# Expert passes in a rotated order, and six projection units as rounded products

## What was changed

The order of the passes is rotated: up 0, up 1, down 0, up 2, down 1 and so on. After the loop come down of the last pass but one and down of the last pass. Chunks and buffers are numbered in that order, up chunks are loaded two at a time from pass 6 on instead of pass 3, the loads of the last passes go to other buffers, and the parameters of the last norm are loaded ahead of the last two passes' weights instead of behind them.

Projection unit 0 is computed by token blocks. Units 1 to 6 (`SPLIT`) are computed as three products of rounded operands (float32r): ScalarE copies weights and `hT` into a high part, VectorE subtracts for the low part. The splitting of the up bias moves from GpSimd to ScalarE (copies) and VectorE (subtractions). VectorE's first steps are also put in another order, so that token block 0 is ready earlier.

```diff
+    SPLIT = range(1, 7)
+        with nc.sbuf_tensor("ring_r", [P, CHUNKS, CW], F32R) as ring_r, \
+                nc.sbuf_tensor("wbuf_r", [P, WBUF // 2, 4096], F32R) as wbuf_r:
+            pass
...
+        def up_at(p, c):
+
+            return c if p == 0 else CHUNKS * p - DNC + c
+
+        def down_at(p, c):
+
+            return CHUNKS * (p + 1) + DNC + c
...
-            for n in range(BUFS, (FIXED + 1) * CHUNKS):
+            for n in range(BUFS, STATIC):
                 if joined(n):
                     if n % 2 == 0:
-                        sp.wait_ge(s["chunk_used"], n + 1 - BUFS + 1)
+                        sp.wait_ge(s["chunk_used"], used(n + 1 - BUFS))
                         load_two(sp, n)
...
+            sp.wait_ge(s["chunk_used"], used(down_at(FIXED - 2, DNC - 1)))
+            for i, v in enumerate((ln2_g, ln2_b)):
+                sp.dma_start(ln2p[:, i, :], v[0].partition_broadcast(P)).then_inc(s["ln2_in"], 16)
...
-            split(g.tensor_copy(bsplit16[0:3 * NE, :], braw))
-            split(g.tensor_tensor(braw, braw, bsplit16[0:3 * NE, :], ALU.subtract))
...
+            def high(u):
+
+                act.wait_ge(win_in[u % WBUF], 16 * (u // WBUF + 1))
+                if u - 4 in SPLIT:
+                    act.wait_ge(s["proj_done"], u - 4 + 1)
+                a.copy(w_high(u), w_raw(u)).then_inc(s["w_high_ready"], 1)
+
+            high(1)
+            for i in range(2):
+                for t in range(TT):
+                    job_is_read(act, ("hT", t, i))
+                a.copy(h_high[:, 4 * i:4 * i + 4, :], hT[:, 4 * i:4 * i + 4, :]).then_inc(s["h_high_ready"], 1)
+            for u in SPLIT[1:3]:
+                high(u)
...
+            for u in SPLIT[3:]:
+                high(u)
+            bias_part(slice(0, 3 * NE), 0)
             sig_gate(0)
             log_gate(0)
             probs(0)
+            bias_part(slice(NE, 2 * NE), 1)
+            bias_part(slice(2 * NE, 3 * NE), 1)
             sig_gate(1)
             probs_turned(0)
             probs(1)
+            bias_part(slice(2 * NE, 3 * NE), 2)
             log_gate(1)
...
+            def low(u):
+
+                dve.wait_ge(s["w_high_ready"], u - SPLIT[0] + 1)
+                v.tensor_tensor(w_low(u), w_raw(u), w_high(u).bitcast(F32), ALU.subtract).then_inc(s["w_low_ready"], 1)
...
             gates(0)
+            bias_rest(slice(0, 3 * NE), 1)
             scores(0)
             rescaled(0)
             shared(0)
             scores(1)
             gates(1)
+            bias_rest(slice(2 * NE, 3 * NE), 2)
             scores(2)
...
+                def rounded(outs, columns=True):
+
+                    high, low = (x.rearrange("p (k n) -> p k n", k=KT) for x in (w_high(u), w_low(u)))
+                    for i, (wp, hp) in enumerate(((high, h_high), (low, h_high), (high, h_low))):
...
+                        for k in range(KT):
+                            for out, wc, hc in outs:
+                                ops = (wp[:, k, wc], hp[:, k, hc])
+                                ins = mm(out, *(ops if columns else ops[::-1]), start=(i == 0 and k == 0),
+                                         stop=(i == 2 and k == KT - 1))
+                    return ins
...
+                if u == 0:
+                    for t in range(TT):
+                        ins = products([(proj_bank(name, c)[:, tiles[t]], tiles[c], tiles[t]) for c in range(2)])
...
+            def expert_pass(p):
+
+                down(p - 1)
+                gather_next(p)
+                act_turned(p)
+                gather_turned(p + 1)
+                put_back(p)
+                gates_turned(p)
+                hidden(p + 1)
...
+            down(last_pass - 1)
+            act_turned(last_pass)
+            put_back(last_pass)
+            gates_turned(last_pass)
+            down(last_pass, last=True)
             pe.wait_ge(s["y_ready"], npass + 1)
```

More of the change, by code:

```diff
@@ L134, in w_raw, with w_high, w_low @@
             return wbuf[:, u % WBUF // 2, u % 2 * 2048:(u % 2 + 1) * 2048]
+        halves_r = ring_r[:, :, :].rearrange("p c (a n) -> p (c a) n", a=2)
+        h_high, h_low = (halves_r[:, i, :].rearrange("p (k n) -> p k n", k=KT) for i in (10, 11))
+        def w_high(u):
+            return halves_r[:, 6 + (u - SPLIT[0]) % 4, :]
+        def w_low(u):
+            return wbuf_r[:, u % WBUF // 2, u % 2 * 2048:(u % 2 + 1) * 2048]
         tail_mem = sb("tail_mem", [P, 4 * NH * TOK + 2 * TT * D])
@@ L306, in buffer, with what, used @@
             return home[:, at * CW:(at + units) * CW]
+        def up_at(p, c):
+            return c if p == 0 else CHUNKS * p - DNC + c
+        def down_at(p, c):
+            return CHUNKS * (p + 1) + DNC + c
+        def what(n):
+            if n < UPC:
+                return 0, n
+            p, c = (n + DNC) // CHUNKS, (n + DNC) % CHUNKS
+            return (p, c) if c < UPC else (p - 1, c)
+        STATIC = down_at(FIXED - 1, DNC)
+        UP_HOME = [up_at(FIXED, c) % BUFS for c in range(UPC)]
+        DOWN_HOME = [down_at(FIXED - 1, c) % BUFS for c in range(DNC)]
+        LAST_HOME = [up_at(FIXED - 1, UPC - DNC + c) % BUFS for c in range(DNC)]
+        def used(n):
+            return n + 1 + DNC
         def joined(n):
-            return DOUBLE <= n < FIXED * CHUNKS and n % CHUNKS < UPC
+            p, c = what(n)
+            return FIRST_DOUBLE <= p < FIXED and c < UPC
         landed, seen = {}, [0] * BUFS
-        for n in range(FIXED * CHUNKS):
+        for n in range(STATIC):
             by = (n - n % 2 if joined(n) else n) % BUFS
@@ L391, in _ @@
                     load_chunk(sp, n)
             sp.wait_ge(s["plan_ready"], 3)
-            npass = sp.value_load(plan[0:1, NPASS:NPASS + 1], min_val=NE, max_val=NPASS - 1)
-            with sp.Fori(NE - 1, npass) as p:
-                e = sp.value_load(plan[0:1, bass.ds(p, 1)], min_val=0, max_val=NE - 1)
[L396 to L400, removed]
+            last_pass = sp.value_load(plan[0:1, NPASS + 1:NPASS + 2], min_val=NE - 1, max_val=NPASS - 2)
@@ new lines, in _ @@
+            sp.wait_ge(s["chunk_used"], used(down_at(FIXED - 2, DNC - 1)))
+            for i, v in enumerate((ln2_g, ln2_b)):
+                sp.dma_start(ln2p[:, i, :], v[0].partition_broadcast(P)).then_inc(s["ln2_in"], 16)
+            with sp.Fori(FIXED, last_pass) as p:
+                e = sp.value_load(plan[0:1, bass.ds(p + 1, 1)], min_val=0, max_val=NE - 1)
+                for c in range(UPC):
+                    sp.wait_ge(s["chunk_used"], p * CHUNKS + used(up_at(1, c)) - CHUNKS)
+                    sp.dma_start(buffer(UP_HOME[c]), source(e, c)).then_inc(chunk_in[UP_HOME[c]], 16)
+                e = sp.value_load(plan[0:1, bass.ds(p, 1)], min_val=0, max_val=NE - 1)
+                for c in range(DNC):
+                    sp.wait_ge(s["chunk_used"], p * CHUNKS + used(down_at(-1, c)))
+                    sp.dma_start(buffer(DOWN_HOME[c]), source(e, UPC + c)).then_inc(chunk_in[DOWN_HOME[c]], 16)
@@ new lines, in _ @@
+            e = sp.value_load(plan[0:1, bass.ds(last_pass, 1)], min_val=0, max_val=NE - 1)
+            sp.wait_ge(s["chunk_used"], used(up_at(FIXED - 1, UPC - 1)))
+            for c in range(DNC):
+                if c < DNC - 1:
+                    sp.dma_start(buffer(LAST_HOME[c]), source(e, UPC + c)).then_inc(chunk_in[LAST_HOME[c]], 16)
+                    continue
+                for i, there in enumerate((chunk_in[LAST_HOME[c]], s["last_in"])):
+                    w = slice(i * CW // 2, (i + 1) * CW // 2)
+                    sp.dma_start(buffer(LAST_HOME[c])[:, w], source(e, UPC + c)[:, w]).then_inc(there, 16)
@@ L556, in sig_out, with bias_part @@
                 a.activation(gz[:, t, :], proj_bank("zg", t)[:, :], ACT.Sigmoid).then_inc(s["zg_sig"], 1)
+            def bias_part(r, n):
+                if n == 0:
+                    act.wait_ge(s["braw_in"], 48)
+                else:
+                    act.wait_ge(s["bias_left"], n)
+                a.copy(bsplit16[r, :], braw[r, :]).then_inc(s["bup_split"], 1)
             unit_is_done(act, "qa")
@@ L624, in expert_pass, with summed, act_turned, gates_turned @@
                     a.activation(sig[:, w], glu[:, w], ACT.Sigmoid, scale=SIG_ALPHA).then_inc(s["sig_ready"], 1)
-                if last:
-                    preload(ACT.Sqrt)
+            def summed(used):
+                act.wait_ge(s["chunk_used"], used)
+                a.copy(ysb, bank[2][:, :]).then_inc(s["y_ready"], 1)
+            def act_turned(p):
+                act.wait_ge(s["actT_ps"], p + 1)
+                a.copy(actT, bank[3][:, :]).then_inc(s["actT_ready"], 1)
+            def gates_turned(p):
                 act.wait_ge(s["put_ps"], p + 2)
                 a.copy(putT[:, :], bank[2][:, 0:TOK]).then_inc(s["put_ready"], 1)
[L629 to L636, removed]
+            def expert_pass(p):
+                activated(p)
+                summed(p * CHUNKS + used(down_at(-1, DNC - 1)))
```

(135 more changed lines are left out.)

100 lines of the change are left out of this document (48 added, 52 removed).

## The computation

```python
h = layer_norm(x, emb_ln_g, emb_ln_b)
proj = h @ w_in                                   # 1024 -> 3328 columns, 13 units of 256
q_a, k_a, v_a, q_h, i_h, zf_fwd, zf_bwd, z_g = split(proj)
attn = windowed_gqa(q_a, k_a, v_a, sink)          # 8 heads of 64, 2 key-value heads, +-128 tokens
rec = hgrn2_bidirectional(q_h, i_h, zf_fwd, zf_bwd, z_g, lb, norm_g)
h = layer_norm(alpha * h + concat(attn, rec) @ w_out, ln1_g, ln1_b)
# top 4 of 32 experts, softmax over the chosen logits
for e in range(32):
    hid = h @ w_up[e] + b_up[e]                   # 1024 -> 2048
    x_glu, x_lin = minimum(hid[..., ::2], 7), clip(hid[..., 1::2], -7, 7)
    act = x_glu * sigmoid(1.702 * x_glu) * (x_lin + 1)
    out += gate[:, e] * (act @ w_down[e] + b_down[e])
h = layer_norm(alpha * h + out, ln2_g, ln2_b)
```

## Where the time went without the edit

| quantity | value |
|---|---|
| median of 3 runs | 1109.07 us (1108.33 to 1109.61) |
| the profiled execution | 1108.76 us, span 1107.0 us |
| TensorE busy | 1056.7 us (95%) |
| VectorE busy | 234.0 us (21%) |
| ScalarE busy | 174.1 us (16%) |
| GpSimd busy | 23.7 us (2%) |
| bytes moved | 428.31 MB, mean 387 GB/s |
| chain that ended last | PE 62%, DMA 35%, DVE 2%, ACT 1% |
| TensorE idle ahead of the up product, ended by its weights | 18.2 + 6.9 + 5.5 us |

### Profiler output for the unedited kernel

The page is one execution under the profiler, slowest core; times in us unless marked ns, Lnnn a source line. Parts: engine busy times, 40 slices in busy tenths (PEclk is TensorE's granted clock), DMA queues, the critical chain, the costliest instruction groups (busy, mean ns, idle before and its releaser), DMA issues.

```text
span 1107.0 us, 12497 instructions
## 1 busy us (share of the span) xinstructions
PE 1056.7 (95%) x5087; PEld 453.7 (41%) x5087; DVE 234.0 (21%) x650; ACT 174.1 (16%) x353; POOL 23.7 (2%) x31
## 2 busy tenths in 40 slices
PE   7999999999999999999999999899999999899995
PEld 6888656333333333333333333333333333333333
DVE  5186344111111111111111111111111111011114
ACT  2173211111111111111111111111111010011111
POOL 2500000000000000000000000000000000000000
PEclk8999999999999999999999999999999999999998
DMA  9733697989999999999999999999999999999993
GB/s 322 210 101 76 282 378 305 407 361 435 433 431 422 435 428 427 430 434 427 424 432 428 432 432 430 433 430 424 434 430 428 428 430 433 426 429 427 426 424 149
DMA packets 38734, 428.31 MB, mean 387 GB/s; under 512 B 4192, under 2 KB 17536, under 8 KB 20416
## 3 DMA queue, kind: packets, MB, share of 16 engines
q1 hardware_dynamic: 37152, 427.17, 92.4%
q10 hardware_dynamic: 1536, 0.43, 0.2%
HBM read 426.02 MB, written 1.05 MB: 386 GB/s over the span
## 4 chain that ended last, share of the span: by engine, by line
PE 62%; DMA 35%; DVE 2%; ACT 1%; issue 0%; DVEq 0%; ACTq 0%
PE bank L1326 21%; DMA ring<-in_w_up_dram 21%; PE bank L1387 14%; PE bank L1073 8%; DMA wbuf<-in_w_up_dram 7%; DMA tail_mem<-in_w_up_dram 7%; PE bank L1294 4%; PE bank L1279 4%; PE bank L1104 3%; PE bank L1287 1%; PE bank L1372 1%; PE bank L1361 1%; PE bank L1054 1%; PE bank L1337 0%; PE bank L1144 0%; PE bank L1177 0%
## 5 line engine op out<-in xcount | busy, mean ns | idle before, releaser
L1326 PE MATMUL bank<-ring,wbuf 128*64 128x512 f32 x1280 | 292.1, 605 | 18.2 <-DMA ring<-in_w_up_dram 18.2
L1326 PEld LDWEIGHTS bank<-ring,wbuf 128*64 128x64 f32 x1280 | 94.6, 139 | 199.6 <-issue 171.3
L1387 PE MATMUL bank<-ring,wbuf 128*64 128x512 f32 x640 | 141.7, 595 | 0.0
L624 ACT ACTIVATE wbuf<-wbuf 128x256 f32<-128x256 f32 x64 | 26.7, 416 | 509.4 <-DVE wbuf L998 509.4
L998 DVE TENSOR_SCALAR wbuf<-bank 128x256 f32<-128x256 f32 x64 | 26.9, 420 | 362.1 <-PE bank L1326 362.1
L1326 PE MATMUL bank<-wbuf 128*64 128x512 f32 x384 | 89.2, 613 | 6.9 <-DMA wbuf<-in_w_up_dram 6.9
L989 DVE TENSOR_SCALAR hT<-iota_s,hT 128x64 f32<-128x64 f32 x62 | 12.9, 252 | 390.0 <-PE bank L1326 390.0
L1326 PE MATMUL bank<-tail_mem,wbuf 128*64 128x512 f32 x384 | 87.5, 603 | 5.5 <-DMA tail_mem<-in_w_up_dram 5.5
L1387 PEld LDWEIGHTS bank<-ring,wbuf 128*64 128x64 f32 x640 | 44.6, 137 | 82.0 <-issue 79.5
L1294 PE MATMUL bank<-wbuf,putT 64*128 64x512 f32 x264 | 65.6, 615 | 0.7 <-ACT wbuf L636 0.7
L1073 PE MATMUL bank<-hT,wbuf 128*128 128x256 f32 x272 | 62.0, 390 | 2.4 <-ACT hT L492 2.4
(11 more groups left out here) (236 smaller groups left out, 685.4 us busy)
## 6 DMA issues: line engine op xcount, KB each, us to landing
ring<-in_w_up_dram SPq DMA_DIRECT2D x32, 4096.0 KB, 38.7
ring<-in_w_down_dram SPq DMA_DIRECT2D x38, 2048.0 KB, 38.8
tail_mem<-in_w_up_dram SPq DMA_DIRECT2D x11, 4096.0 KB, 37.0
wbuf<-in_w_up_dram SPq DMA_DIRECT2D x11, 4096.0 KB, 37.7
ring<-in_w_up_dram SPq DMA_DIRECT2D x14, 2048.0 KB, 17.7
wbuf<-in_w_down_dram SPq DMA_DIRECT2D x12, 2048.0 KB, 38.9
tail_mem<-in_w_down_dram SPq DMA_DIRECT2D x12, 2048.0 KB, 38.7
wbuf<-in_w_in_dram SPq DMA_DIRECT2D x13, 1024.0 KB, 9.7
```

The lines of the kernel that those rows point to most:

```text
L624: a.activation(sig[:, w], glu[:, w], ACT.Sigmoid, scale=SIG_ALPHA).then_inc(s["sig_ready"], 1)
L1326: ins = mm(bank[n][c * SLOTS:(c + 1) * SLOTS, :], xT[:, k, :], wk[:, o:o + 512], start=(k == 0), stop=(k == KT - 1))
L1387: ins = mm(bank[2][c * SLOTS:(c + 1) * SLOTS, :], actT[:, at:at + SLOTS], wk[:, a * D + c * 512:a * D + (c + 1) * 512], start=(i == 0 and ...
```

## A guess before measuring

TensorE's waits until about 160 us, then the weight stream at about 430 GB/s, were taken as bounds. -6 + 1.5 + 2.4 - 2, about -4 us, and a little more for a smoother stream, gave 1104.0 us, range 1096 to 1112.

## Measured

Change in run time: -0.44%.

The changed kernel takes 1103.83 us (median of 6 runs, 1102.51 to 1106.44) against 1108.75 us (6 runs, 1107.99 to 1109.61): ratio 0.9956, 95% interval 0.9945 to 0.9966. It is 4.9 us faster. The profiled execution is the fastest of the six, 1102.51 us with a span of 1100.7 us.

A forecast was written before the change was run, and what follows sets the result against it.

The forecast's parts named there:

- the front: Projection ahead of the experts: rounded units, first unit by token blocks, less new waits; net gain of 6 us.
- What bounds the kernel: TensorE's chain until about 160 us, weight stream after 200 us; an earlier stream start brings an earlier end.
- A unit of 16 products: Projection, exact products: 272 matmul instructions take 62.0 us, two per product, so about 7.0 us a unit.
- A rounded unit: Projection: three rounded passes instead of four make 5.3 us; six units save about 10 us.
- new waits of TensorE for the attention probabilities: Before the experts: added VectorE work eats TensorE's slacks of 3.0 and 1.4 us; 3 to 5 us of waits.
- The order of the first chunks: Start of the expert stage: rotation orders chunks a little worse for the stream, about 1.5 us more idle DMA.
- The norm parameters ahead of the weights: Weight stream: 1 MB of last-norm parameters now goes ahead of weights, costing 2.4 us at 430 GB/s.
- The tail: End of the kernel: only the down product stands behind the last weights; a win of about 2 us.
- a little more for a smoother stream: Expert stage, weight stream: a small further gain beyond about -4 us, leading to 1104.0 us.
- The strongest way to the other side: Projection: 128- or 256-column rounded products no faster per pass, three dearer than one exact; 1116 us or more; slower 0.17.

The follow-up runs named there:

- the new front alone: All of the change outside the expert stage, on the old order of passes, against the kernel before: 1105.96 us, ratio 0.9963.
- the rotation alone: Kernel before with rotated passes, their loads, up chunks joined from pass 6 and earlier last-norm parameters, old projection code: 1106.61 us, ratio 0.9974.

## Afterwards

### Why the prediction was right, and where its terms were not

The forecast was 1104.0 us, with 1096 to 1112 us around it, and faster at 0.67; 1103.83 us was measured. The total was near by luck: the front gave 3 us less than forecast, and the later joining of up chunks, which had hardly a place in the sum, gave 2.6 to 3.2 us by itself.

**What bounds the kernel: held, but for the last passes of the kernel before.** The prediction said that after 200 us the weight stream sets the time and that reordering passes saves nothing in the middle. The stream moves 430 GB/s between 800 and 1000 us in both kernels, and moving the 1 MB of norm parameters behind the last weights made the changed kernel 2.9 us faster (1100.90 us). In the kernel before the chain leaves the stream at 1019.47 us, and its last 88 us are work of the engines. That an earlier start of the experts brings the end forward by as much was not borne out: in the profile of the new front alone the start is 4.29 us earlier and the last down product 2.74 us.

**The front, forecast 6 us: too high.** With the new front alone the kernel took 1105.96 against 1108.93 us, 3.0 us faster. A unit of 16 products was put at about 7.0 us; the row it was taken from (62.0 us for 136 products) gives 7.3 us, but at full clock the timeline of the kernel before has 7.0 us (32 products in 13.98 us), so this slip did no harm. A rounded unit was put at 5.3 us and measured 5.9 us (0.122 us a product), and the unit of keys and values, whose value half is multiplied in blocks of 128 columns, became dearer, about 8 us against 7.2 us, since a rounded product of 128 columns costs nearly what one of 256 does. So six units took about 37.3 us instead of 42.2, 5 us less and not 10. That three rounded passes beat the exact product fits the Trainium skill (FP8 and Floating Point Precision, TensorE Precision Notes), by which a true FP32 product takes four passes: an exact one of 256 columns took 0.44 us here, 0.11 us for each pass.

The forecast of 3 to 5 us of new waits of TensorE for the attention probabilities held: 1.46 and 1.78 us, and 0.17 us for a score, 3.4 us together. In the pair of profiles the experts start 5.83 us earlier, but that pair may flatter the front. The kernel before had a granted clock of 0.61 at 14 to 20 us and 0.66 at 165 to 170 us, the changed one 1.00 in both. With 35.2 us for the first five units at full clock against 37.1 us taken, the first low stretch cost the kernel before about 1.9 us; the second cost 1.6 us, as the same steps from the first router product to the next stage took 8.94 us before and 7.30 us after. In a profile of the new front alone the clock at 14 to 20 us was 0.92 and the experts started at 177.28 us, 1.5 us later than in the changed kernel's profile. Part of the clock may still be the front's doing: at 14 to 20 us it was 0.51 to 0.72 in the four profiles with the old front and 0.69 to 1.00 in the four with the new one.

**The order of the first chunks, forecast to cost 1.5 us: open, not timed by itself.** With up chunks joined from pass 6 on, the old order moved 399 GB/s over the first 120 us of the experts, the rotated one 392 with the rotation alone and 395 in the changed kernel: 0.5 to 0.8 MB less, or 1.1 to 2.0 us. With chunks joined from pass 3 on, the rotated order moved 389 GB/s, and two profiles of the old order 386 and 390, so no cost shows there.

**The norm parameters ahead of the weights, forecast 2.4 us: right.** Moving them behind the last weights saved 2.9 us.

**The tail, forecast to win 2 us because only the down product stands behind the last weights: the reason was wrong, the size is not timed by itself.** TensorE is not waiting for those weights. After the last chunk of the pass before has landed at 1073.49 us, the chain runs through half a down product, turning, adding back and the gates to 1080.69 us, and then through a whole down product. The chain of the kernel after, start and length:

```profile
1045.49 28.00 DMA ring<-in_w_down_dram
1073.49 0.04 issue
1073.54 3.65 PE bank L1546 x16
1077.19 0.68 PE bank L1532 x4
1077.87 0.01 issue
1077.88 1.99 PE bank L1446 x8
1079.87 0.38 PE bank L1518 x2
1080.25 0.02 issue
1080.27 0.38 ACT putT L708
1080.65 0.04 issue
1080.69 7.11 PE bank L1546 x32
```

The last piece of weights, issued at 1047.9 us, lands 35.4 us later, at 1083.3 us; the last down product has then been running since 1080.69 us and ends at 1087.80 us, 4.5 us behind that landing. Before, the last piece lands at 1088.2 us (issued at 1066.7 us, 21.5 us to landing) and the last down product, begun at 1086.96 us, ends at 1094.03 us, 5.8 us behind. By this estimate the tail gave 1.3 us, not 2, and in neither kernel did the last down product begin only after its weights were all there.

**The missed step: joining up chunks three passes later.** The change also loads up chunks in pairs (4 MB) only from pass 6 on, before from pass 3. The prediction had "a little more for a smoother stream", worth under 1 us in its sum. It was a main term: that number alone, in the old kernel, brought 3.2 us (1105.71 against 1108.86 us), and the rotation without it brought nothing (1109.17 us). A paired load waits until both its buffers are free, and was issued 3.4 us later than a single one, at a time when the stream still waited for buffers.

**The strongest way to the other side**, three rounded products dearer than an exact one, did not come in 256 columns (0.37 against 0.44 us); in 128 columns it did (some 0.33 to 0.38 against 0.23 us).

**The main cause, outright.** Two gains make the 4.9 us: the new front (3.0 us by itself) and up chunks loaded singly until pass 6 (3.2 us by itself in the old order, and 2.6 us in the rotated one, 1106.61 against 1109.17 us). The lengths of the expert stage in the profiles agree in sign: 905.39 and 906.94 us in the old order with pairs from pass 3 and 903.67 us with pairs from pass 6, 907.12 us against 904.27 to 905.04 us in the rotated order. The rotation with its early load of the norm parameters adds nothing: without the later joining it took 1109.17 us against 1108.86 us. Front (3.0) and the whole of the rest (1106.61 against 1108.93 us, 2.3) add up to 5.3 us, near the 4.9 measured. As the early parameters cost 2.9 us and the rotation with them only 0.3, the rotated order by itself may be worth some 2.6 us; the intervals are 2.4 to 3.4 us wide and no run had the rotated order alone, so that stays open.

### What to carry to other kernels

While a stream of loads still waits for buffers, let each buffer be refilled alone; what a load over two buffers gains later was not tested here. Before work is put on VectorE or GpSimd, look at what the other does in the same stretch: a VectorE operation with two inputs in SBUF and a GpSimd operation that reads SBUF ran one after the other here. A single pair of profiles can differ by some 3 us of granted clock, and two profiles of one order of passes by 1.5 us in the same stage: price the parts of a difference by timed runs that do one part alone.

### What the runs showed of the hardware that had not been expected

- A rounded (float32r) product costs 0.11 to 0.125 us for 128 columns and 0.122 to 0.13 us for 256, with weight loads busy for 20.00 of 20.00 us.
- VectorE and GpSimd held each other up for whole instructions: a VectorE operation of 1.23 us took 5.02 us, a GpSimd operation of 4.06 us took 6.00 us.
- The granted clock between 165 and 170 us was 0.66 to 0.67 in three of the four profiled kernels with the old front (1.00 in the fourth) and 1.00 in all four with the new one. What makes it fall there was not found.
- The stream's last 6 us run at half rate in every kernel looked at: from 1076 to 1082 us the changed kernel's DMA share is 0.53, 0.49 and 0.39 in steps of 2 us. The cause was not tested.
